# Order of the weighing step and of the weight splits in the attention stages of a fused two-block decoder on one core

## The diff under test

In the hybrid mixer and in MLA the weighing of pair k-2 is issued in front of turn k-1 in each step; ScalarE's half of the store moves in front of its copy k-1. In the mixer the two bigger stores of the linear heads move on VectorE from behind diagonal 0 to behind maximum 2, and the low part of weight chunk 1, written under another condition, keeps its place between the stores of pairs 2 and 3. In cross attention the split of weight chunk 0 moves forward: on ScalarE behind the copy of head 0, in front of the last query piece's product, on VectorE in front of the maximum of head 3. The split of chunk 1 moves in front of the copy of head 3 on ScalarE and in front of the store of head 2 on VectorE. Nothing is added or removed.

```diff
@@ pe_hybrid
             if step == 1:
                 pe_linear_heads(PE, l)
+            else:
+                weigh(step - 2)
             pe_pair_turn(PE, st, step - 1, fox_room)
-            if step >= 2:
-                weigh(step - 2)
@@ act_hybrid
+            if step >= 2:
+                act_store(ACT, st, 4 + step - 2, 1, weighed[st, step - 2])
             if step == n_pairs:
                 act_out_hi(ACT, st, MIX_PARTS, 1)
             if step <= n_pairs:
                 act_pair_T(ACT, st, step - 1, fox_room)
-            if step >= 2:
-                act_store(ACT, st, 4 + step - 2, 1, weighed[st, step - 2])
@@ dve_hybrid
             if 2 <= step < n_pairs:
                 fox_max(step)
+            if step == 2:
+                for k in range(0, HEADS_H, 2):
+                    dve_store(DVE, st, k, 2, small[:, l:l + 1])
             if step <= n_pairs:
                 dve_pair_diag(DVE, st, step - 1, fox_room)
-            if step == 1:
-                for k in range(0, HEADS_H, 2):
-                    dve_store(DVE, st, k, 2, small[:, l:l + 1])
-            if step == n_pairs + 1:
-                dve_out_lo(DVE, st, MIX_PARTS, 1)
             if step >= 2:
                 dve_store(DVE, st, 4 + step - 2, 1)
+            if step == n_pairs:
+                dve_out_lo(DVE, st, MIX_PARTS, 1)
@@ act_cross
             if p == 6:
                 act_cross_T(ACT, l, 0)
-        act_out_hi(ACT, st, OUT_PARTS, 0)
+                act_out_hi(ACT, st, OUT_PARTS, 0)
         act_cross_T(ACT, l, 1)
         act_cross_exp(ACT, l, 3)
         store(0)
         act_cross_T(ACT, l, 2)
         store(1)
+        act_out_hi(ACT, st, OUT_PARTS, 1)
         act_cross_T(ACT, l, 3)
         store(2)
-        act_out_hi(ACT, st, OUT_PARTS, 1)
         store(3)
@@ dve_cross
+        dve_out_lo(DVE, st, OUT_PARTS, 0)
         dve_cross_max(DVE, l, 3)
-        dve_out_lo(DVE, st, OUT_PARTS, 0)
         dve_cross_diag(DVE, l, 2)
         dve_store(DVE, st, 0, 2)
         dve_cross_diag(DVE, l, 3)
         dve_store(DVE, st, 2, 2)
+        dve_out_lo(DVE, st, OUT_PARTS, 1)
         dve_store(DVE, st, 4, 2)
-        dve_out_lo(DVE, st, OUT_PARTS, 1)
         dve_store(DVE, st, 6, 2)
@@ pe_mla
+            if step >= 2:
+                pe_mla_weigh(PE, step - 2)
             if step >= 1:
                 pe_pair_turn(PE, "mla", step - 1, mla_room)
             if step + 2 < ML_PAIRS and step % 2 == 0:
                 pe_rotate(PE, ("mla", "rope", step // 2 + 1), P, ml_tmp[step // 2 % 2], ml_swap, LATER_BANK)
-            if step >= 2:
-                pe_mla_weigh(PE, step - 2)
@@ act_mla
+            if step >= 2:
+                act_store(ACT, "mla", step - 2, 1, weighed["mla", step - 2])
             if 1 <= step <= ML_PAIRS:
                 act_pair_T(ACT, "mla", step - 1, mla_room)
-            if step >= 2:
-                act_store(ACT, "mla", step - 2, 1, weighed["mla", step - 2])
```

## The computation

```python
def first_block(x, mem, ...):
    for l in range(2):
        x = x + 0.5 * swiglu(rms_norm(x, ffn1_norm[l]), ...)            # 1024 -> 2816 -> 1024
        x = x + hybrid_mixer(rms_norm(x, mix_norm[l]), ...)
        x = x + memory_cross_attention(rms_norm(x, cross_norm[l]), rms_norm(mem, mem_norm[l]), ...)
        x = x + 0.5 * swiglu(rms_norm(x, ffn2_norm[l]), ...)
    return rms_norm(x, final_norm)

def hybrid_mixer(h, w_in, lb, out_norm_w, fox_bf, w_out):
    z = h @ w_in
    o_h = hgrn2_chunk_scan(...)          # 4 heads of 128: linear attention with decay, normed and gated
    o_f = forgetting_attention(...)      # 8 heads of 64: causal softmax with forget gates
    return concatenate([o_h, o_f]) @ w_out

def memory_cross_attention(h, m, wq, wk, wv, wo):
    # 4 heads of 256: softmax(q k^T / 16) v over the 256 memory rows
    return o @ wo

def second_block(x, ...):
    for l in range(2):                   # swiglu, mixer, swiglu
        ...                              # l == 0: NSA and dilated attention; l == 1: MLA, 16 heads
```

## Baseline

| | us |
|---|---|
| median of 3 runs | 2506.09 |
| lowest, highest | 2498.23, 2512.93 |
| the profiled execution | 2505.04 |
| its span, first to last instruction | 2503.7 |
| TensorE busy in the span | 2365.7 (94%) |
| VectorE, ScalarE busy | 1390.0 (56%), 1167.1 (47%) |
| mean granted TensorE clock | 0.977 |

### Its profile

How to read it: one execution, slowest core, us unless ns; L and a number is a source line. 1 busy time by engine, 2 the same in 40 slices (tenths; PEclk the granted TensorE clock), 3 DMA queues, 4 the chain that set the end, 5 groups by cost and what they waited for, 6 DMA issues and landing times.

```text
span 2503.7 us, 30661 instructions
## 1 busy us (share of the span) xinstructions
PE 2365.7 (94%) x12338; PEld 1926.2 (77%) x12338; DVE 1390.0 (56%) x2101; ACT 1167.1 (47%) x1928; POOL 34.9 (1%) x50
## 2 busy tenths in 40 slices
PE   7999998999999999989999899999899999988998
PEld 6888566778878885767788788776688788756886
DVE  5653863366565638743665665434565566434665
ACT  5543443455554535443545454314554455344553
POOL 0001000000000010000000000000000000000000
PEclk9999999999999999999999999989999999989999
DMA  7672332266656624323566466331466566404663
GB/s 221 185 223 104 136 102 101 101 189 182 200 152 199 204 95 166 102 86 117 167 181 201 144 190 192 113 133 68 126 202 193 161 192 187 163 34 126 186 193 109
DMA packets 446117, 383.59 MB, mean 153 GB/s; under 512 B 12557, under 2 KB 376090, under 8 KB 445850
## 3 DMA queue, kind: packets, MB, share of 16 engines
q1 hardware_dynamic: 445706, 380.58, 49.0%
q10 hardware_dynamic: 272, 1.05, 0.1%
HBM read 380.54 MB, written 1.05 MB: 152 GB/s over the span
## 4 chain that ended last, share of the span: by engine, by line
PE 88%; DVE 7%; ACT 3%; issue 1%; POOL 1%; DMA 0%; ACTq 0%
PE psum L445 26%; PE psum L468 18%; PE psum L450 13%; PE psum L709 8%; PE psum L717 7%; PE psum L571 3%; PE psum L1288 2%; PE psum L678 2%; PE psum L631 1%; DVE arena_r L407 1%; PE psum L700 1%; DVE ring_r L556 1%; DVE hat L282 1%; PE psum L891 1%; PE psum L298 1%
## 5 line engine op out<-in xcount | busy, mean ns | idle before, releaser
L445 PE MATMUL psum<-arena_r 128*128 128x512 f32 x2816 | 710.5, 394 | 4.5 <-ACT arena_r L402 4.5
L445 PEld LDWEIGHTS psum<-arena_r 128*128 128x128 f32 x2816 | 521.4, 190 | 108.9 <-DVE arena_r L313 8.6
L468 PE MATMUL psum<-arena_r 128*128 128x512 f32 x2112 | 513.0, 392 | 6.5 <-DVE arena_r L517 6.5
L468 PEld LDWEIGHTS psum<-arena_r 128*128 128x128 f32 x2112 | 385.2, 188 | 82.5 <-issue 9.7
L407 DVE TENSOR_TENSOR arena_r<-gu_w,arena_r 128x1024 fp32r<-128x1024 f32 x352 | 429.3, 1222 | 7.6 <-ACT arena_r L402 7.6
L450 PEld LDWEIGHTS psum<-arena_r 128*128 128x128 f32 x2816 | 385.0, 191 | 27.5
L485 ACT ACTIVATE arena<-psum 128x512 f32<-128x512 f32 x176 | 105.1, 597 | 626.5 <-PE psum L450 626.5
L510 DVE TENSOR_TENSOR arena<-psum,arena 128x512 f32<-128x512 f32 x176 | 121.7, 692 | 493.5 <-ACT arena L485 493.2
L450 PE MATMUL psum<-arena_r 128*128 128x256 f32 x2816 | 393.4, 283 | 0.0
L402 ACT ACTIVATE arena_r<-gu_w 128x1024 fp32r<-128x1024 f32 x352 | 368.8, 1051 | 0.0
L418 DVE TENSOR_TENSOR arena_r<-dn_w,arena_r 128x1024 fp32r<-128x1024 f32 x176 | 214.6, 1219 | 3.5 <-ACT arena_r L413 3.5
(11 more groups left out here) (280 smaller groups left out, 2104.4 us busy)
## 6 DMA issues: line engine op xcount, KB each, us to landing
gu_w<-in_ffn_w_gate SPq DMA_DIRECT2D x176, 512.0 KB, 4.0
gu_w<-in_ffn_w_up SPq DMA_DIRECT2D x176, 512.0 KB, 5.4
dn_w<-in_ffn_w_down SPq DMA_DIRECT2D x176, 512.0 KB, 5.9
ring<-in_w_in SPq DMA_DIRECT2D x14, 2048.0 KB, 8.4
ring<-in_ev_w_in SPq DMA_DIRECT2D x5, 2048.0 KB, 8.1
ring<-in_cross_wk SPq DMA_DIRECT2D x4, 2048.0 KB, 9.1
ring<-in_cross_wv SPq DMA_DIRECT2D x4, 2048.0 KB, 8.0
ring<-in_w_out SPq DMA_DIRECT2D x4, 2048.0 KB, 8.9
```

The costliest lines, as they stand in the source:

```text
L445: PE.matmul(psum[:, g, :], gu_hi_t[:, s, j, k * P:(k + 1) * P], flat(hT_parts[:, k, :, :]), start=(k == 0), stop=False, skip_group_check=True)
L468: t = PE.matmul(psum[:, ACC[2 * i + half], :], l[:, s, i * P:(i + 1) * P], r[:, s, half * 512:(half + 1) * 512], start=(b == 0 and p == 0) ...
```

## Timing with the edit

The kernel now needs 1.2% less time.

| | before | changed |
|---|---|---|
| median, us | 2507.13 | 2475.61 |
| lowest, highest | 2497.37, 2513.24 | 2471.78, 2480.04 |
| runs | 6 | 6 |
| the profiled execution, its span | 2505.04, 2503.7 | 2471.78, 2470.5 |
| mean granted clock | 0.977 | 0.985 |

The ratio is 0.9877, with an interval of 0.9854 to 0.9900: 31 us faster, between 25 and 37. Measured once more (changed_again), the same kernel gave 0.9860 (0.9847 to 0.9873).

The account below looks back on a forecast made before the run. TensorE, 88% of the last chain, was taken as the bound, so only its waits and slow clock could be won. Terms 5.7 + 7.1 + 8.5 + 2 x 2.1 = 25.5 us gave 2480.6 us, range 2472 to 2492.

Parts of the forecast that it names:

- The bound and the loop: Mixer and MLA tails: TensorE waits in a 5.52 us loop per pair; afterwards loops of 4.04 and 3.3 us remain.
- Rival 3: Mixer and MLA loop stays about 5.5 us on ScalarE; only 6 us won, 2500.1 us; chance 0.10.
- First mixer: First hybrid mixer's tail: output projection starts at 398.4 instead of 404.11, 5.7 us won, 1.7 of it slow clock.
- Second mixer: Second hybrid mixer, same code with a longer slow stretch of 3.1 us: 5.7 + 1.4 = 7.1 us won.
- MLA: MLA's last turns: projection at 2271.3 instead of 2279.12, plus 0.7 of slow start; 8.5 us won, 3.1 slow clock.
- Cross attention: Both cross attention layers: moved weight splits remove waits before the projection, 2.1 us won a layer.
- The step that left that loss in: Cross attention: TensorE still idles about 2 us before the projection, so its slow clock, 1.6 us per layer, stays.
- rival 2: Cross attention keeps full clock as well: 28.7 us won, 2477.4 us; chance 0.07.
- Clock in the tails: Mixers' and MLA's tails: no wait long enough remains, so the granted clock there is 1.00.
- rivals 1: Slow clock stretches stay in the tails although waits shrink: 17.6 us won, 2488.5 us; chance 0.20.
- 4 (2535): Clock stays low into the projection after the three tails: 29 us slower, 2535 us; chance 0.05.
- The 7.9 us booked for the three tails: Slow clock counted as won in the mixers' and MLA's tails: 1.7 + 3.1 + 3.1 us.

Follow-up runs that it names:

- act_store_behind_copy: The changed kernel with ScalarE's store put back behind its copy in the mixers and MLA, TensorE and VectorE keeping the new order; 2489.36 us, ratio 0.9920.
- cross_filled: The changed kernel with cross attention's weigh 2 and turn 3 issued in front of the projection's first block; 2470.43 us, ratio 0.9851.
- both_filled: The changed kernel with cross_filled's edit plus two pass groups of the projection's first block in front of weighs awaiting a copy; 2465.44 us, ratio 0.9838.

## Review

### Why the prediction was right, and where it was off

**The bound and the loop: right.** Turns came 3.77 and 3.28 apart in the mixer, for the 4.04 and 3.3 of the working; act_store_behind_copy showed that TensorE's order alone does not open the loop and that ScalarE's has to move with it. Rival 3 (the loop does not shorten, 2500.1) describes that kernel's spacing rather than the change.

**First mixer: 5.7 forecast, 6.05 in the pair of traces.** From copy 0 to the projection 10.18 us (387.36 to 397.54) for 10.5. Waits of 0.90 for line 686 and 0.39 for 669 came as forecast.

**Second mixer: 7.1 forecast, 7.65 in the pair.** Over more traces the term was too small for both mixers. With the new order a mixer took 35.6 in every trace that left it as the change has it. With the old order it took 41.48 to 44.85, a mean of 42.95 over six. That makes 7.35 each, 14.7 for the two, where the sum had 12.8. Some 0.6 of the missing 1.9 is the path: from copy 0 to the projection it was 10.18 us for 10.5, in each mixer. The rest, 1.3, is **slow clock of the kernel before, mis-sized because it was read from short stretches of one trace.** (1 - granted clock) times the length of the whole tail is 1.7, 1.7 and 5.1 us in the first mixer with the old order, and 3.4 in the second in all three traces; the sum booked 1.7 and 3.1.

**MLA: 8.5 forecast, 8.7 in the pair**, 9.2 by means (77.07 over three old, 67.87 over the seven that have the changed order). The last turns, the weigh's new wait, and the projection:

```profile
2238.31 1.60 PE L678 MATMUL psum<-arena 128*128 128x128 f32 x12
2240.82 0.87 PE L700 MATMUL psum<-arena 128*64 128x256 f32 x8 [0.90 <-ACT arena L686]
2241.62 1.60 PE L678 MATMUL psum<-arena 128*128 128x128 f32 x12
...
2244.92 1.60 PE L678 MATMUL psum<-arena 128*128 128x128 f32 x12
2246.28 1.17 PE L571 MATMUL psum<-arena_r,heads_hi_r 128*128 128x512 f32 x4
```

From turn 5 to the projection 7.97 us, for 8.1. Turn 1's wait of 2.15 became 1.35, as weigh 0 now fills 0.80 of it; the new waits behind the rotations were 0.52 and 1.02, for the 0.7 and 0.85 taken:

```profile
2213.82 1.58 PE L678 MATMUL psum<-arena 128*128 128x128 f32 x12 [1.35 <-DVE arena L669]
...
2216.51 1.13 PE L1822 MATMUL psum<-arena,ring 128*128 128x256 f32 x4 [0.52 <-DVE arena L1425]
...
2230.96 2.17 PE L631 MATMUL psum<-arena 64*128 64x128 f32 x16 [1.02 <-issue]
```

**Cross attention: 2 x 2.1 forecast.** The time from the first turn to the projection fell from 19.70 to 17.49 in each layer, 2.2, and no wait is left in front of line 1318. The rest of the 3.87 and 5.55 is clock: behind the wait, instructions that the change leaves alone ran faster in that pair. The step that left that loss in, because the clock had fallen after 1.95 us idle, failed as a rule: after the same 1.95 it was 1.00 once and 0.58 once, and over the 20 layers of all traces that have this wait the clock fell around the projection's start in 13 and not in 7. Over all traces the layer takes 50.91 to 53.53 with the new order (mean 52.20 of 12) and 53.15 to 56.87 with the old (mean 54.74 of 8), 2.5 a layer. So the clock gave some 0.3 a layer beyond the waits, though single layers differ by far more, and rival 2 (the clock kept there, 2477.4) holds in some executions and not in others.

**Clock in the tails: right.** It is 1.00 over both mixers' tails and in MLA's up to the projection; rivals 1 (2488.5) and 4 (2535) are out. That is more than one lucky execution: in the nine traces that have the mixers' new weigh and store the clock is 1.00 over all 18 tails, and every one of the six with the old order lost 1.7 us or more to it. The 7.9 us booked for the three tails were too few: MLA's old tail lost 5.1 us in each of three traces, of which the window of the earlier trace rows holds 3.1. Some of the rest was booked beside it, as the projection's slow start (0.7) and the 0.4 behind turn 1.

**The sum.** Means over the traces give 14.7 + 9.2 + 5.1 = 29.0 us for the forecast 25.5. The forecast was low by 3.5: 1.9 in the mixers, 0.7 in MLA, 0.9 in cross attention's clock. The runs give 31 (25 to 37) and 35 (32 to 38). The profiled pair's 33.2 also holds 3.35 of an untouched stage, which is luck of the pair. All that lies outside the three kinds of stages took 2229.2 to 2236.5 us over the 13 traces, 2230.7 in the kernel before, 2229.3 and 2229.2 in the changed one, so no gain shows there beyond that spread. How much of the excess over 29.0 belongs to the change stays open.

### What to carry to other kernels

In a software pipeline over in-order queues, follow one late instruction backwards through all engines and ask at each whether what stands in front of it belongs to an older item that could have been finished sooner. One engine is not enough: with ScalarE's store left in its old place the loop kept its 5.44 us. The even mixer of this kernel had the new order all along, weigh in front of turn in `pe_even` and store in front of copy in `act_even`; comparing sister loops is a quick way to find such a place. Where short waits remain, put independent work into them, and price the clock from several traces: in the stages with waits of 1.5 us and more it was the part that changed most between executions.

### What the runs showed of the hardware

**A wait of one length, two clocks.** After 1.95 us idle the granted clock stayed at 1.00 in one trace and fell to 0.58 over 4 us in another; it fell in 13 of the 20 layers with this wait. After 3.75 us idle the passes ran slow in both layers. In the four layers of cross_filled and both_filled, where that wait is gone, and in all 18 new mixer tails, with waits of at most 0.90, it did not fall. A rule of the Trainium skill, TensorE: Matmul & The Clock Gate, Part 1, says that the monitor behind the clock runs free of the program. By that rule equal code pays a different amount each time. The traces agree in the first mixer, whose old tail took 41.48 to 44.85 us; the second mixer's old tail took 43.19 to 43.26 in the same three traces.

**A slow stretch with a busy TensorE.** In the even mixer, which no kernel here changes, the clock was 0.73 for 10 us in the kernel before, with TensorE busy throughout and in the 16 us ahead of it too, and 1.00 at the same place in the changed one:

```profile
1631.00:1641.00 10.00, 10.00 (x60) 9.19 (x59) 1.42 (x5) 2.22 (x5) 0.00 (x0) 0.73 0.38 119
```

```profile
1607.00:1617.00 10.00, 10.00 (x72) 9.47 (x71) 1.97 (x7) 2.60 (x6) 0.00 (x0) 1.00 0.41 132
```

That stage took 189.15 to 196.03 us over all traces. The changed kernel has the two shortest, 189.15 and 189.32, but cross_filled, which contains the whole change, took 192.99. What sets it was not tried.
